# Gate projections as three rounded products, with 28 modulation rows moved to later stages

### What is the reference?

```python
mod = jax.nn.silu(c) @ ada_w[layer] + ada_b[layer]           # 96 rows of 128 outputs, 2048 long
shift1, scale1, gate1, shift2, scale2, gate2 = jnp.split(mod[:, None, :], 6, axis=-1)
xn = rms_norm(h, norm1_g[layer]) * (1.0 + scale1) + shift1
proj = xn @ w_in[layer]                                      # q, k, v, then p_in, gate_a, gate_b
...
p_in = proj[..., off:off + POOL_WIDTH]                       # 4 tiles of 128 outputs
gate_a = jax.nn.sigmoid(proj[..., off + POOL_WIDTH:off + POOL_WIDTH + D])    # 16 tiles
gate_b = jax.nn.sigmoid(proj[..., off + POOL_WIDTH + D:])                    # 16 tiles
q = apply_rope(q, pos)
k = apply_rope(k, pos)
attn = dilated_mixture_attention(q, k, v)
pool = multiscale_pool(p_in, pool_mix[layer], pool_scale[layer])
merged = gate_a * (attn @ w_attn_branch[layer]) + gate_b * (pool @ w_pool_branch[layer])
h = h + gate1 * (merged @ w_out[layer])
xn2 = rms_norm(h, norm2_g[layer]) * (1.0 + scale2) + shift2
h = h + gate2 * peer_ffn(xn2, ...)                           # 128 + 128 expert tiles
```

### Which lines change?

The 36 gate tiles become split tiles: ScalarE's `high` and VectorE's `low`, in a form of two halves of 1024 columns, run two tiles ahead of TensorE, over the same ring and piece buffers as the value tiles. For that the rounded normed input stays alive through the gate stage: it takes the residual's place in `hT`, its low part takes the place of the normed input, and the input is loaded again before the output projection adds to it. The second gate overwrites the queries and keys of heads that attention has done with, so those are put in another order. 48 rather than 64 of the rows 32 to 95 are computed up to the end of the gate stage (two more of them beside the values, 32 rather than 50 in the gate stage), 16 (the second gate of the first block) in the output projection. The second block's rows all go to the experts' turns: 14 (19 reductions) in six of them, 12 (14 reductions) in the last.

```diff
-GATE_ROWS = (7, 7, 5, 7, 6, 6, 6, 6)
+ROW_SLOT = [r % 4 for r in range(16)] + [r % 2 for r in range(48)]
+EARLY_ROWS = 48
+DUAL, SINGLE = 5, 9
+PER_TURN = DUAL + SINGLE
+LAST_DUAL, LAST_SINGLE = 2, 10
+SECOND_HALF = {17: 8, 18: 9, 19: 10, 20: 11, 22: 12, 23: 13, 25: 14, 26: 15, 28: 16, 29: 17, 31: 18}
...
+        sb("lead", [P, 16])
         hT = sb("hT", [P, KC, T])
+        sb("behind", [P, 112])
...
-        gb = room(68, KC, T)
+        gb = qk[:, 0:KC, :]
...
-        XL1, XH1 = split_room("x_low_1", 52, KC, T), split_room("x_high_1", 68, KC, T)
-        W1 = split_room("w_parts_1", 84 + APART, DEEP, PB * P)
+        XL1 = split_room("x_low_1", 0, KC, T)
+        XH1 = nc.alloc_sbuf_tensor_at("x_high_1", [P, KC, T], F32R, offset=nc.lookup_mloc("hT").addr)[:]
+        W1 = split_room("w_parts_1", 68 + APART, DEEP, PB * P)
...
# SyncE, among the loads of the branch tiles
+                if t == RING - 1:
+                    sp.wait_ge(acc_full, OUTS["branch"])
+                    sp.dma_start(hT[:], A["x"]).then_inc(x_in, 16)
...
# GpSimd
-            for r in range(64):
...
-            pool_e.dma_start(cb[:, 0, :], A["c_2"]).then_inc(c2_in, 16)
-            pool_e.dma_start(cb[:, 1, :], A["c_ctx_2"]).then_inc(c2_in, 16)
+            for r in range(EARLY_ROWS):
+                row_load(r)
             pool_e.wait_ge(acc_full, OUTS["wo"])
-            for u in range(12):
-                ada_load(64 + u, u % 2, A["ada"][96 + u])
+            for r in range(EARLY_ROWS, 64):
+                row_load(r)
...
# ScalarE
             for n in range(HEADS):
-                if n + 2 < HEADS:
-                    tile_in("v", 0, 0, n + 2)
-                    high(W1, "v", 0, 0, n + 2, (n + 2) % RING)
+                name, u = ("v", n + 2) if n + 2 < HEADS else ("gate", n + 2 - HEADS)
+                tile_in(name, 0, 0, u)
+                high(W1, name, 0, 0, u, u % RING)
...
             for k in range(36):
+                if k + 2 < 36:
+                    tile_in("gate", 0, 0, k + 2)
+                    high(W1, "gate", 0, 0, k + 2, (k + 2) % RING)
...
+                    if k in (20, 26, 32):
+                        act.wait_ge(s_ready, 2 * ((k - 20) // 6) + 2)
...
# TensorE
-                one(TILES["gate"] + k, o,
-                    lambda s, b: blocks(ps[:, b, 0:T], s, KC, lambda c: X[:, c, :]).then_inc(acc_full, 1))
+                bank(OUTS["gate"] + k)
+                split_tile("gate", 0, 0, k, ps[:, (OUTS["gate"] + k) % BANKS, 0:T], W1, lambda c: XH1[:, c, :],
+                           lambda c: XL1[:, c, :])
...
# VectorE
+            def low_wide(parts, ready, u, slot):
+                for j in (0, 2):
+                    m = (PIECES * u + j) % DEEP
+                    cols = slice(j * PB * P, (j + 2) * PB * P)
+                    dve.wait_ge(hi_ready, ready + j + 1)
+                    vv.tensor_tensor(ring_low[:, slot, cols], ring[:, slot, cols],
+                                     parts[:, m:m + 2, :].rearrange("p a b -> p (a b)").bitcast(F32),
+                                     ALU.subtract).then_inc(lo_ready, 2)
...
+                gate_low(4 * u + 2)
                 dve.wait_ge(s_ready, u + 1)
...
-                for _ in range(2):
+                if u != 2:
                     ada_static(at, mod1[:, at:at + 1])
                     at += 1
-                if u == 2:
-                    pool_rows()
+                gate_low(4 * u + 3)
                 dve.wait_ge(exp_ready, u + 1)
                 ch.link(vv.reciprocal(small[:, 3:4], small[:, 1:2]))
                 vv.tensor_scalar(s, s, small[:, 3:4], None, ALU.mult).then_inc(p_ready, 1)
-                for _ in range(GATE_ROWS[u] - 2):
+                if u == 2:
+                    pool_rows()
+                else:
                     ada_static(at, mod1[:, at:at + 1])
                     at += 1
+                for k in (4 * u + 4, 4 * u + 5):
+                    gate_low(k)
+                    ada_static(at, mod1[:, at:at + 1])
+                    at += 1
...
# VectorE, output projection
+                    if n == 1:
+                        dve.wait_ge(x_in, 32)
...
-                    for r in ([n - 1] if n < 8 else [7, 8] if n == 8 else [n] if n < 16 else []):
-                        row_of_next(r, junk_wo, 16 * TWO_SLOTS)
+                    for r in ([n - 1] if n < 15 else [14, 15] if n == 15 else []):
+                        ada_static(80 + r, mod1[:, 80 + r:81 + r])
...
```

More of the change, by code:

```diff
@@ L58 @@
 ROWS_AHEAD = 2
-GATE_ROWS = (7, 7, 5, 7, 6, 6, 6, 6)
-ROW_SLOT = [r % 2 for r in range(14)] + [j % 4 for j in range(26)] + [(3, 0, 1)[j % 3] for j in range(12)] + \
-    [j % 2 for j in range(12)]
+ROW_SLOT = [r % 4 for r in range(16)] + [r % 2 for r in range(48)]
[4 more added lines that the diff above has]
+SECOND_HALF = {17: 8, 18: 9, 19: 10, 20: 11, 22: 12, 23: 13, 25: 14, 26: 15, 28: 16, 29: 17, 31: 18}
+SECOND_HALF_LAST = {20: 8, 21: 9, 23: 10, 24: 11, 26: 12, 27: 13}
 ROW_TURN = [ROW_SLOT[:r].count(ROW_SLOT[r]) for r in range(64)]
@@ L102 @@
 _t = _n = 0
-for _name, _tiles, _pieces, _outs in (("qk", 24, 4, 24), ("v", 12, 4, 12), ("branch", 8, 4, 32), ("wo", 16, 4, 16),
+for _name, _tiles, _pieces, _outs in (("qk", 24, 4, 24), ("v", 12, 4, 12), ("gate", 36, 4, 36), ("branch", 8, 4, 32), ("wo", 16, 4, 16),
                                       ("wq", 16, 4, 16), ("first", 16, 4, 16), ("peer", 224, 4, 224), ("q2", 8, 4, 8),
@@ L204, in build_program @@
         modc = sb("modc", [P, 32])
-        modt = sb("modt", [P, 16])
+        modt = sb("modt", [P, 32])
         coef = sb("coef", [P, KC])
@@ L209, in build_program @@
         small = sb("small", [P, 16])
+        sb("filler", [P, 112])
         arena = sb("arena", [P, 105 * 256])
@@ L252, in build_program @@
         ga = room(52, KC, T)
-        gb = room(68, KC, T)
[L254 to L257, removed]
+        gb = qk[:, 0:KC, :]
+        row_room = [ada[:, 0, :], ada[:, 1, :], room(52, D), room(60, D)]
+        pads = [room(84.25 + 4.25 * j, 4, PAD + T) for j in range(3)]
+        attn = room(97, SLOTS, T)
+        pool = room(101, 4, T)
         cbt = cb[:, 1, :]
@@ L287, in build_program @@
         FL, FH = split_room("first_low", 32, 16, T), split_room("first_high", 48, 16, T)
-        junk_wo = room(72, D)
-        WB = split_room("w_parts_branch", 84 + APART, BRANCH_DEEP, PB * P)
+        WB = split_room("w_parts_branch", 84.5 + APART, BRANCH_DEEP, PB * P)
         BX = split_room("branch_parts", 105, 2, 2, 4, T)
@@ L573, in _, with row_load @@
             pool_e.wait_ge(a0_used, 32)
-            for r in range(64):
+            def row_load(r):
                 if row_free(r) is not None:
                     pool_e.wait_ge(a_free, row_free(r))
-                elif ROW_SLOT[r] >= 2:
-                    pool_e.wait_ge(acc_full, OUTS["gate"])
                 pool_e.dma_start(row_room[ROW_SLOT[r]], A["ada"][32 + r]).then_inc(a_slot[ROW_SLOT[r]], 16)
-            pool_e.wait_ge(a_free, TWO + 64)
-            pool_e.wait_ge(acc_full, OUTS["branch"])
-            pool_e.dma_start(cb[:, 0, :], A["c_2"]).then_inc(c2_in, 16)
-            pool_e.dma_start(cb[:, 1, :], A["c_ctx_2"]).then_inc(c2_in, 16)
+            for r in range(EARLY_ROWS):
+                row_load(r)
             pool_e.wait_ge(acc_full, OUTS["wo"])
-            for u in range(12):
-                ada_load(64 + u, u % 2, A["ada"][96 + u])
+            for r in range(EARLY_ROWS, 64):
+                row_load(r)
             pool_e.wait_ge(acc_full, OUTS["wq"])
@@ L607, in turn_loads @@
             def turn_loads(i, last=False):
-                for u in range(12):
+                for u in range(LAST_DUAL + LAST_SINGLE if last else PER_TURN):
                     if last and u == 6:
@@ L611, in turn_loads @@
                         pool_e.dma_start(ctxT, A["ctx"]).then_inc(ctx_in, 16)
-                    ada_load(i * 12 + (76 + u), u % 2, A["ada"][i * 12 + (108 + u)])
+                    ada_load(i * PER_TURN + (64 + u), u % 2, A["ada"][i * PER_TURN + (96 + u)])
                     if u == 7 and not last:
@@ L757, in _ @@
             for k in range(36):
-                o = OUTS["gate"] + k + (4 if k > MIX_AFTER else 0)
+                if k + 2 < 36:
+                    tile_in("gate", 0, 0, k + 2)
+                    high(W1, "gate", 0, 0, k + 2, (k + 2) % RING)
+                o = OUTS["gate"] + k
                 act.wait_ge(acc_full, o + 1)
@@ L762, in _ @@
                 else:
-                    if k == 20:
+                    if k == 4:
                         act.wait_ge(a_free, TWO + rows_of_slot(2))
-                    if k == 28:
+                    if k == 12:
                         act.wait_ge(a_free, TWO + rows_of_slot(3))
+                    if k in (20, 26, 32):
+                        act.wait_ge(s_ready, 2 * ((k - 20) // 6) + 2)
                     to = ga[:, k - 4, :] if k < 20 else gb[:, k - 20, :]
@@ L793, in _ @@
```

(87 more changed lines are left out.)

### What did one profiled run look like?

The page is one execution under the profiler, slowest core; times in us unless marked ns, Lnnn a source line. Parts: engine busy times, 40 slices in busy tenths (PEclk is TensorE's granted clock), DMA queues, the critical chain, the costliest instruction groups (busy, mean ns, idle before and its releaser), DMA issues.

```text
span 3572.3 us, 70831 instructions
## 1 busy us (share of the span) xinstructions
PE 3476.8 (97%) x27550; PEld 3335.7 (93%) x27550; DVE 2546.8 (71%) x4371; ACT 1747.9 (49%) x3211; POOL 116.1 (3%) x209
## 2 busy tenths in 40 slices
PE   6899999999999999999999999999999999999998
PEld 5898889998899999999999999988967999999998
DVE  7986547888658797978787878943356776767555
ACT  4531115546855454545454545642155655555444
POOL 0001100000100000000000000000000000000000
PEclk9999999999999999999999999999999999999999
DMA  9979876744666868686767777542211455555554
GB/s 397 406 267 367 341 289 231 268 177 149 224 254 236 314 246 308 247 307 253 302 251 302 263 299 283 208 141 95 75 68 47 168 199 188 195 192 193 182 194 162
DMA packets 118195, 829.40 MB, mean 232 GB/s; under 512 B 13105, under 2 KB 13233, under 8 KB 26801
## 3 DMA queue, kind: packets, MB, share of 16 engines
q1 hardware_dynamic: 88416, 619.20, 47.3%
q0 software_dynamic: 29520, 206.58, 15.1%
HBM read 806.86 MB, written 16.78 MB: 231 GB/s over the span
## 4 chain that ended last, share of the span: by engine, by line
PE 86%; DVE 7%; ACT 3%; DMA 3%; issue 1%; POOL 0%; SPq 0%; DVEq 0%; ACTq 0%
PE ps L1210 23%; PE ps L1212 23%; PE ps L1211 23%; PE ps L1185 8%; DVE arena L1803 2%; PE ps L1300 2%; PE ps L1302 1%; PE ps L1303 1%; ACT arena L627 1%; DVE ring_low L1793 1%; DMA ada<-in_ada 1%; DMA gates_scratch<-arena 1%; PE ps L1617 1%; PE ps L1237 1%; PE ps L1238 0%
## 5 line engine op out<-in xcount | busy, mean ns | idle before, releaser
L627 ACT ACTIVATE w_parts<-ring 128x512 fp32r<-128x512 f32 x1288 | 791.5, 631 | 910.8 <-PE ps L1212 680.0
L1793 DVE TENSOR_TENSOR ring_low<-ring,w_parts 128x512 fp32r<-128x512 f32 x1288 | 831.5, 687 | 384.8 <-ACT w_parts L627 341.4
L1212 PE MATMUL ps<-x_high,ring_low 128*128 128x256 f32 (+1 forms) x3840 | 1081.2, 282 | 0.0
L1212 PEld LDWEIGHTS ps<-x_high,ring_low 128*128 128x128 f32 x3840 | 720.9, 188 | 7.7
L1210 PE MATMUL ps<-x_high,w_parts 128*128 128x256 f32 (+1 forms) x2464 | 701.8, 285 | 1.7 <-DVE ring_low L1793 0.9
L1211 PE MATMUL ps<-x_low,w_parts 128*128 128x256 f32 (+1 forms) x2464 | 700.6, 284 | 0.0
L1793 DVE TENSOR_TENSOR ring_low<-ring,w_parts_ff 128x512 fp32r<-128x512 f32 (+1 forms) x544 | 356.4, 674 | 200.1 <-ACT w_parts_ff L627 193.2
L1210 PE MATMUL ps<-at_high,w_parts 128*128 128x256 f32 x1792 | 494.6, 276 | 0.0
L1212 PE MATMUL ps<-at_high,ring_low 128*128 128x256 f32 x1792 | 494.6, 276 | 0.0
L1211 PE MATMUL ps<-at_low,w_parts 128*128 128x256 f32 x1792 | 494.6, 276 | 0.0
L627 ACT ACTIVATE w_parts_ff<-ring 128x512 fp32r<-128x512 f32 (+1 forms) x544 | 331.9, 618 | 315.1 <-PE ps L1212 251.7
(11 more groups left out here) (312 smaller groups left out, 6511.3 us busy)
## 6 DMA issues: line engine op xcount, KB each, us to landing
ada<-in_ada POOLq DMA_DIRECT2D x144, 1024.0 KB, 7.1
ring<-in_peer_down SPq DMA_DIRECT2D x128, 1024.0 KB, 4.9
ring<-in_peer_up SPq DMA_DIRECT2D x128, 1024.0 KB, 6.3
ring<-in_w_in SPq DMA_DIRECT2D x102, 1024.0 KB, 6.6
ring<-in_w_up SPq DMA_DIRECT2D x88, 1024.0 KB, 4.8
ring<-in_w_down SPq DMA_DIRECT2D x64, 704.0 KB, 4.0
arena<-in_ada SPq DMA_DIRECT2D x32, 1024.0 KB, 8.6
arena<-in_ada POOLq DMA_DIRECT2D x16, 1024.0 KB, 8.0
```

Source lines behind the costliest of these rows:

```text
L627: return nc.scalar.activation(*a, **k)
L1212: ins = mm(to, w_low, high(k), start=False, stop=(k == k_all - 1))
L1793: vv.tensor_tensor(ring_low[:, slot, cols], ring[:, slot, cols], parts[:, m, 0:w].bitcast(F32), ALU.subtract).then_inc(lo_ready, 1)
```

### What were the times without the change?

| | before |
|---|---|
| time, median of 3 | 3569.85 us (3569.53 to 3570.11) |
| profiled execution | 3573.96 us, its span 3572.3 us |
| granted TensorE clock, mean | 0.995 |
| busy: TensorE / VectorE / ScalarE | 3476.8 / 2546.8 / 1747.9 us |
| chain that ended last | PE 86%, DVE 7%, ACT 3%, DMA 3% |

### What did the forecast say?

It took TensorE, without gaps, to bound the 270 us gate stage: 57 us less from split products, minus some 4 us for waits and 2 us in the value stage, gave 3519 us, range 3508 to 3543.

### Did it help?

New time over old: 0.9866, so faster.

3522.38 us, median of four runs (3520.31 to 3526.95), against 3569.90: ratio 0.9866, interval 0.9854 to 0.9879, or 47.5 us less. The profiled execution took 3526.95 us, the longest of the four, its span 3525.1 us.

What follows compares the result with a forecast made beforehand.

Steps and rivals of the forecast that it cites:

- The products' term: Gate stage: 36 tiles as split products at 5.43 us instead of 7.02 us plain, 57 us less.
- Attention between the tiles: Gate stage: the other 17 us of TensorE's time, attention and pooling, stay as they are.
- the 4 us allowed for waits in the stage: Some 4 us taken off the 57 us gain for waits between engines.
- Subtractions in time for TensorE: Gate stage: VectorE goes from 147 to about 194 of some 215 us, fitting with little slack.
- The rival: VectorE's order holds the gate stage at 270 us, added expert reductions cost 18 us: 3588 us; slower given 0.04.
- Value stage: Stage before the gates: two rows and first tiles' parts on a VectorE busy 57 of 72 us; 2 us lost.
- The experts' 16 added reductions: Experts' turns: 37 us more on a VectorE busy for 82% under a gapless TensorE; counted as nothing.
- The output projection: It keeps its 16 reductions; the input's reload ends long before its use; no loss counted.
- an allowance of 6 us for waits and the value stage: Some 4 us for waits between engines and 2 us for the value stage, taken off the 57 us.

### Why was the prediction right?

The forecast was 3519 us (3508 to 3543), faster; measured were 3522.4. The main cause is the one forecast: each of the 36 gate tiles costs TensorE 5.44 us as 48 split products instead of 6.91 us as 16 plain fp32 products, and TensorE set the length of that stage before and after (busy for all of 270 us and for 218 of 219). 36 x 1.47 = 53 us; the stage, from its first product to the first one of the next stage, fell from 271 to 221 us, by 50.1. With the plain products put back and all else left as changed, the stage took 271 us again, and the kernel 3576.7 us, 53.5 more than with the split ones beside it (47.6 by the fastest runs of both).

- **The products' term, forecast as 57 us, was 53.** The step that was off is the price of a plain tile, read as 252.8 us / 36 = 7.02 from the group's busy time. Busy times of groups add up to more than the clock where pipelined matmuls overlap each other's ends (here 252.8 us of tiles and 23.6 of attention's groups in 268.5 us). Evictions 6.91 us apart give the true one. The split tile's 5.43 us, taken from the experts' pace of 1767 products in 200 us, was right to 0.01.
- **Attention between the tiles, forecast to stay at its length, got longer by 2.6 us**: 268.5 us from the first gate product to the first of pooling, less 36 x 6.906, leaves 19.9 before; 218.3 less 36 x 5.44 leaves 22.5 after. This took the place of the 4 us allowed for waits in the stage. 1.6 us of it stand at the first tile (7.77 us to the start of the next one, against 6.16 at the same place of the later units of attention), and TensorE's one wait for VectorE, 1.0 us, is among them; what in the rest costs more was not tried.
- **Subtractions in time for TensorE, forecast as a fit with little slack: true.** VectorE was busy for 187 of 219 us (194 of 215 were forecast), and TensorE waited 1 us for it. With 18 reductions added to the stage, 41 us, VectorE was busy for 222 of 227 us and the kernel took 10.3 us more, with TensorE waiting 4.6 us for the softmax and 0.7 for subtractions. That is still 36 us less than the kernel before: moving the rows' reductions out gained nothing alone (the run with plain products, with the rows moved, was 0.1% slower than before), and beside the split products it was worth some 10 us; most of the gain does not hang on it. What the moved loads were worth was not tried. The rival, that the stage stays at 270 us behind VectorE's order, did not come.
- **Value stage, forecast 2 us longer: 0.1 between these two traces.** Its VectorE went from 57 to 62 busy us of 72, and TensorE's 72 did not move. In the other four traces, of the kernel after the change and its variants, the gate stage began between 272.0 and 274.3 us, so this is not resolved to better than 2 us.
- **The experts' 16 added reductions, forecast free: true.** From the first query product to the end it took 2875.6 us before and 2875.5 after, with VectorE busy for 170 of 200 us instead of 165.
- **The output projection, forecast unchanged, lost time at its end.** The 16 reductions were the same, but they now need 16 loads instead of 12 through two buffers, and the last tile has two rows. The last modulation row landed 3.9 us after VectorE was free and started 4.4 us after TensorE's last product, instead of 0.4; the residual's last chunk waited behind it, and TensorE waited 6.4 us for the sum of squares instead of 2.5. From the last product to the first query product it took 15.1 us instead of 10.5. In that stretch, after the change, the granted clock was 0.78, so part of it was run at the lower of the two levels, 1.2 GHz rather than 2.4 (the columns are length, the engines' busy time, granted clock, DMA's share and GB/s):

```profile
634.60:650.00 15.40, 8.56 (x30) 6.20 (x29) 10.58 (x16) 5.75 (x12) 0.53 (x1) 0.78 0.46 182
```

  18 products there took 6.29 us instead of 4.53, after the 6.4 us in which TensorE stood still. With one of the rows put back into the gate stage the wait was 0.5 us, the 18 products took 4.53 us at a granted clock of 1.00, and the same stretch took 8.5 us. In that trace the query products began only 2.6 us earlier, since the gate stage had begun 1.0 us later and the first 96 products of the output projection took 2.8 us more at a lower granted clock (0.80 instead of 1.00). The median was 3521.3 us against 3523.3 with ranges that overlap, so no gain in the end is shown.

The sum of what the traces show: -50.1 in the gate stage, -1.6 in the branch stage and the output projection together, +4.6 at the norm, -0.1 behind it: 47.2 us less, of 51 forecast. Of the 1.6, 0.9 are the first 96 products of the output projection (13.6 us at a granted clock of 0.79 before, 12.6 at 0.89 after). They took 11.0 at 1.00 in another execution of the kernel after the change, so this part cannot be put down to the change. Two errors of 4 to 5 us each (the plain tile too dear, the end of the output projection left out) were partly made good by an allowance of 6 us for waits and the value stage, of which 3 were needed, and by the 1.6 us. That the sum came out 4 us off, and not 8 or 9, is in part luck.

The Trainium skill's page "FP8 and Floating Point Precision", section "TensorE Precision Notes", says that true fp32 takes four passes through the array, and the Trainium skill's page "TensorE: Matmul & The Clock Gate", section "Wait — 56ns, not 53.3ns?", that products start N / 2.4 GHz and some 2.5 ns apart. An estimate from the two pages is 16 x 4 x 109 ns = 6.99 us for a plain tile and 48 x 109 ns = 5.24 for a split one; the traces have 6.91 and 5.44, so the estimate is 1% high for the plain tile and 4% low for the split one.

### What carries over to other kernels?

Price a stage from events that follow each other (evictions, the first products of stages), not from a group's busy time over its count. Where TensorE has no gap and the other engines idle, trading a plain fp32 product for three rounded ones pays by the tile (here 1.47 us of 6.91), as long as the subtractions fit beside what VectorE already does there. Work moved out to make room gave nothing by itself and some 10 of 53 us beside the cheaper products, and its new place must be checked for loads, not only for busy time. A row in front of the last update of a stage delays the next norm by as much as it starts after the stage's last product (here 4.4 us instead of 0.4, with TensorE's wait 6.4 us instead of 2.5). The same kernel's stages can differ by more than a microsecond in two executions with the granted clock (12.6 and 11.0 us for the same 96 products at 0.89 and 1.00), so a difference of that size between two traces needs the clock of the stretch beside it.

### What did the runs show of the hardware?

One subtraction of 1024 columns took 1.22 us, two of 512 take 2 x 0.686 = 1.37: joining two pieces saved 0.15 us of VectorE's time each time, 11 us over 36 tiles of four pieces. The Trainium skill's page "VectorE: DVE Perf Modes", in its section on the TRN2 errata, gives (N + 151) / 0.96 ns for an fp32 `tensor_tensor` addition; the trace agrees, with 1222 ns for its 1224 and 686 for its 691.

Split products of the gate tiles started 113 to 114 ns apart and those of the value tiles, in which the tokens are the weights that stay in the array, 118 ns; with 36 tiles of 48 products, 4 ns are 7 us. Why the second kind is slower was not tried.

After a wait of 3.1 us for VectorE, the first 96 products of the output projection took 12.6 us in one execution of the kernel after the change (granted clock 0.89 from 537.0 to 552.7 us) and 11.0 in another (1.00 from 537.3 to 551.4 us). In the kernel before, after a wait of 3.4 us, they took 13.6 (0.79 from 588.0 to 604.4 us): there the first ones started 213 ns apart and the later ones 113. Why the clock falls in one execution and not in another was not tried.
